# Gathers written out one by one on GpSimd, without index copies; the last block's row and sum in PSUM

**Profile.** How to read it: one execution, slowest core, us unless ns; L and a number is a source line. 1 busy time by engine, 2 the same in 40 slices (tenths; PEclk the granted TensorE clock), 3 DMA queues, 4 the chain that set the end, 5 groups by cost and what they waited for, 6 DMA issues and landing times.

```text
span 3650.4 us, 18653 instructions
## 1 busy us (share of the span) xinstructions
PE 1192.8 (33%) x4612; PEld 818.6 (22%) x4612; DVE 2758.2 (76%) x2783; ACT 170.6 (5%) x353; POOL 2365.1 (65%) x1170
## 2 busy tenths in 40 slices
PE   7999744553000242155630044244550000000000
PEld 3785631342000121122530022131450000000000
DVE  0120598775999878986859977997649998888888
ACT  1110100000000000100000000010000000000000
POOL 0020258784777885786836776578555678888886
PEclk9999977676555565576765576567775555555555
DMA  6336699997999999999968899899996899999998
GB/s 233 121 111 232 246 413 412 414 414 309 364 368 356 417 415 406 373 410 406 411 269 337 345 415 412 321 388 413 391 383 274 324 372 391 379 385 387 386 374 337
DMA packets 255040, 1287.99 MB, mean 353 GB/s; under 512 B 22784, under 2 KB 26880, under 8 KB 122496
## 3 DMA queue, kind: packets, MB, share of 16 engines
q0 software_dynamic: 147728, 1074.86, 73.5%
q1 hardware_dynamic: 107248, 212.37, 15.8%
HBM read 1285.05 MB, written 2.10 MB: 353 GB/s over the span
## 4 chain that ended last, share of the span: by engine, by line
DMA 33%; DVE 29%; PE 17%; issue 12%; POOL 6%; SPq 1%; ACT 1%; another core or an unknown queue 0%; POOLq 0%; DVEq 0%; PEldq 0%; ACTq 0%
DVE X L1046 20%; PE ps L625 8%; DMA HT<-in_peer_wq 6%; POOL ring L439 6%; DMA HT<-in_w_out 4%; PE ps L641 4%; PE ps L621 3%; DMA MT<-in_w_out 3%; DMA ring<-in_peer_v,cur 3%; DMA A<-in_peer_wq 3%; DMA PR<-in_peer_wq 3%; DMA ring<-in_peer_u,cur 2%; DMA PR<-in_w_uq 2%; DMA MT<-in_w_uq 2%; DMA PR<-in_w_out 2%
## 5 line engine op out<-in xcount | busy, mean ns | idle before, releaser
L439 POOL DMA_INDIRECT ring<-in_peer_v,cur x512 | 1107.9, 2164 | 507.1 <-DVE X L1046 331.9
L439 POOL DMA_INDIRECT ring<-in_peer_u,cur x512 | 1082.2, 2114 | 370.7 <-DVE dots L1040 193.1
L1040 DVE CUSTOM_DVE_ANT_0 kdup<-ring,H 128x2048 bf16<-128x2048 f32 x512 | 1174.4, 2294 | 183.0 <-DMA ring<-in_peer_u,cur 170.0
L1046 DVE SCALAR_TENSOR_TENSOR X<-ring,wgt,X 128x2048 f32<-128x2048 f32 x512 | 1204.7, 2353 | 133.2 <-DMA ring<-in_peer_v,cur 107.8
L604 PE MATMUL ps<-ident,H 128*128 128x128 f32 x144 | 29.2, 390 | 654.9 <-DVE H L876 653.8
L625 PE MATMUL ps<-PR,MT 128*128 128x512 f32 x240 | 165.7, 856 | 173.5 <-DMA PR<-in_w_out 100.6
L432 POOL COPY cur<-eidx 128x8 uint32 x128 | 143.2, 1119 | 93.5 <-DVE eidx L989 93.0
L621 PE MATMUL ps<-HT,PR 128*128 128x128 f32 x1024 | 160.8, 333 | 99.3 <-DMA PR<-in_peer_wq 96.7
L621 PEld LDWEIGHTS ps<-HT,PR 128*128 128x128 f32 x1024 | 156.6, 246 | 103.9 <-DMA PR<-in_peer_wq 95.6
L604 PEld LDWEIGHTS ps<-ident,H 128*128 128x128 f32 x144 | 26.6, 209 | 657.7 <-issue 657.7
L641 PE MATMUL ps<-HT,ring 128*128 128x256 f32 x768 | 169.9, 383 | 1.3 <-ACT PR L525 1.3
(11 more groups left out here) (177 smaller groups left out, 1350.3 us busy)
## 6 DMA issues: line engine op xcount, KB each, us to landing
ring<-in_w_in SPq DMA_DIRECT2D x18, 2048.0 KB, 9.1
PR<-in_peer_wq SPq DMA_DIRECT2D x32, 1024.0 KB, 30.1
PR<-in_w_out SPq DMA_DIRECT2D x24, 1024.0 KB, 40.6
ring<-in_w_out SPq DMA_DIRECT2D x8, 2048.0 KB, 8.0
A<-in_peer_wq SPq DMA_DIRECT2D x16, 1024.0 KB
A<-in_w_out SPq DMA_DIRECT2D x12, 1024.0 KB
HT<-in_peer_wq SPq DMA_DIRECT2D x8, 1024.0 KB
ring<-in_peer_u,cur POOLq DMA_INDIRECT x512, 11.9
```

Source lines behind the costliest of these rows:

```text
L439: pool.indirect_dma_start(ring[:, r, :], None, table, bass.IndirectOffsetOnAxis(cur[:, o, r:r + 1], 0)).then_inc(landed[r], 16)
L1040: V.tensor_tensor_reduce(out=junk, in0=ring[:, s % RING, :], in1=H[:, b, :], scale=1.0, scalar=0.0, op0=ALU.mult, op1=ALU.add, accum_out=t ...
L1046: V.scalar_tensor_tensor(out=X[:, b, :], in0=ring[:, s % RING, :], scalar=weight, in1=X[:, b, :], op0=ALU.mult, op1=ALU.add).then_inc(ring ...
```

**Starting point.**

- runs (3): 3647.42, 3649.43, 3647.42 us; median 3647.42
- profiled execution, span from first to last instruction: 3650.4 us
- busy, share of the span: DVE 2758.2 us (76%), POOL 2365.1 (65%), PE 1192.8 (33%), ACT 170.6 (5%)
- moved by DMA: 1287.99 MB, mean 353 GB/s

**Reference program.**

```python
def one_block(xb):                                  # 128 positions
    q = (xb @ w_q).reshape(BLOCK, PEER_HEADS, 2, PEER_HALF)
    s = jnp.einsum('thcd,hcnd->thcn', q, sub_keys)
    top_s, top_i = lax.top_k(s, PEER_TOPK)
    ...
    eidx = ...                                      # 8 heads x 16 experts for each position
    g = jax.nn.softmax(best_s, axis=-1)
    ue = u[eidx]                                    # rows of 2048 from a table of 16384
    ve = v[eidx]
    act = jax.nn.gelu(jnp.einsum('thkd,td->thk', ue, xb), approximate=False)
    return jnp.einsum('thk,thkd->td', (g * act), ve)
```

**Patch.** Two things change. First, POOL's gather loop is written out: 1024 gathers in a row, each reading its row numbers straight from `eidx`, with a constant in its wait. The tile `cur`, its 128 copies and their waits are gone, and so are the loops and the registers of the waits. Second, for the last block of layer 2, ACT copies the normalised row `H[:, 1, :]` and the residual `X[:, 1, :]` into PSUM in 8 instructions once the last routing is done; phase 6 then reads its second operand from PSUM (`last_h`), phase 7 keeps its running sum there (`last_x`), and the final norm of block 1 reads that sum.

```diff
--- before.py
+++ after.py
@@ -155,7 +155,6 @@
         gsum = sb("gsum", [P, 2, PEER_H])
         gate = sb("gate", [P, NB, SLOTS])
         eidx = sb("eidx", [P, NB, SLOTS], u32)
-        cur = sb("cur", [P, 2, 8], u32)
         dots16 = sb("dots16", [P, PEER_K])
         dots = sb("dots", [P, SLOTS])
         wgt = sb("wgt", [P, SLOTS])
@@ -215,6 +214,8 @@
 
         def bank(i, n=1, w=512):
             return ps[:, i * 512:(i + n - 1) * 512 + w]
+
+        last_h, last_x = bank(0, 4), bank(4, 4)
 
 
         x_loaded, gain_loaded, small_loaded = sem("x_loaded"), sem("gain_loaded"), sem("small_loaded")
@@ -243,10 +244,10 @@
                                                   sem("gexp_done"), sem("routed"))
         part_read = sem("part_read")
         heads_routed = sem("heads_routed")
-        idx_cur = sem("idx_cur")
         landed = [sem(f"landed{i}") for i in range(RING)]
         ring_free = sem("ring_free")
         dots_saved, dots_ready, gelu_ready = sem("dots_saved"), sem("dots_ready"), sem("gelu_ready")
+        lifted = sem("lifted")
         vec_step, act_step, pool_step = sem("vec_step"), sem("act_step"), sem("pool_step")
 
         gains = [norm_mix0, norm_ffn0, norm_mix1, norm_ffn1, norm_final]
@@ -423,21 +424,13 @@
 
             def gather(layer, b, table, phase):
 
-                with pool.Fori(0, PEER_H) as i:
-                    if phase == 0:
-                        pool.wait_ge(heads_routed, i + 1)
-                        pool.nop(nofuse=True)
-                    for o in range(2):
-
-                        nc.gpsimd.tensor_copy(cur[:, o, :], eidx[:, b, bass.ds(i * 16 + o * 8, 8)]).then_inc(idx_cur, 1)
-                        pool.wait_ge(idx_cur, i * 2 + (phase * 16 + o + 1))
-                        pool.nop(nofuse=True)
-                        for r in range(RING):
-
-                            pool.wait_ge(ring_free, i * 16 + (phase * SLOTS + o * 8 + r + 1))
-                            pool.nop(nofuse=True)
-                            pool.indirect_dma_start(ring[:, r, :], None, table,
-                                                    bass.IndirectOffsetOnAxis(cur[:, o, r:r + 1], 0)).then_inc(landed[r], 16)
+                for n in range(SLOTS):
+                    if phase == 0 and n % PEER_K == 0:
+                        pool.wait_ge(heads_routed, n // PEER_K + 1)
+                    pool.wait_ge(ring_free, phase * SLOTS + n + 1)
+                    pool.indirect_dma_start(ring[:, n % RING, :], None, table,
+                                            bass.IndirectOffsetOnAxis(eidx[:, b, n:n + 1], 0)
+                                            ).then_inc(landed[n % RING], 16)
 
             pool.wait_ge(w_used, sum(row[2] for row in LARGE))
             for layer in range(2):
@@ -586,11 +579,18 @@
                 copy_transposes("h3", b)
                 copy_queries("wq1", b)
                 gate_exp(1, b)
+            act.wait_ge(routed, 4)
+            for c in range(4):
+                nc.scalar.copy(bank(c), H[:, 1, c * CH:(c + 1) * CH]).then_inc(lifted, 1)
+            for c in range(4):
+                nc.scalar.copy(bank(4 + c), X[:, 1, c * CH:(c + 1) * CH]).then_inc(lifted, 1)
             act.wait_ge(ring_free, RING + 6 * SLOTS)
             squares(7)
             gelus(1, 1)
             act.wait_ge(ring_free, RING + 8 * SLOTS)
-            squares(8)
+            nc.scalar.activation(H[:, 1, :], last_x, ACT.Square, accum_out=stat[:, 0, 1:2]).then_inc(sq_done, 1)
+            act.wait_ge(var_ready, 9)
+            nc.scalar.activation(stat[:, 3, 1:2], stat[:, 2, 1:2], ACT.Sqrt).then_inc(root_ready, 1)
 
 
         @block.tensor
@@ -873,7 +873,8 @@
                              root_ready, n + 1)
                 dve.wait_ge(gain_loaded, 16 * gains_loaded(n))
                 for b in blocks:
-                    V.scalar_tensor_tensor(out=H[:, b, :], in0=X[:, b, :], scalar=stat[:, 5, b:b + 1],
+                    V.scalar_tensor_tensor(out=H[:, b, :], in0=last_x if n == 8 else X[:, b, :],
+                                           scalar=stat[:, 5, b:b + 1],
                                            in1=gain[:, :], op0=ALU.mult, op1=ALU.mult).then_inc(h_ready, 1)
                 dve.wait_ge(h_ready, norm_before(n + 1))
 
@@ -1037,13 +1038,15 @@
             def dot(b, phase, i, s, to):
                 dve.wait_ge(ring_free, i * PEER_K + (phase * SLOTS + s + RING))
                 dve.wait_ge(landed[s % RING], i * 32 + 16 * (phase * SLOTS // RING + s // RING + 1))
-                V.tensor_tensor_reduce(out=junk, in0=ring[:, s % RING, :], in1=H[:, b, :], scale=1.0, scalar=0.0,
+                V.tensor_tensor_reduce(out=junk, in0=ring[:, s % RING, :],
+                                       in1=last_h if phase == 6 else H[:, b, :], scale=1.0, scalar=0.0,
                                        op0=ALU.mult, op1=ALU.add, accum_out=to).then_inc(ring_free, 1)
 
             def weigh(b, phase, i, s, weight):
                 dve.wait_ge(ring_free, i * PEER_K + (phase * SLOTS + s + RING))
                 dve.wait_ge(landed[s % RING], i * 32 + 16 * (phase * SLOTS // RING + s // RING + 1))
-                V.scalar_tensor_tensor(out=X[:, b, :], in0=ring[:, s % RING, :], scalar=weight, in1=X[:, b, :],
+                acc = last_x if phase == 7 else X[:, b, :]
+                V.scalar_tensor_tensor(out=acc, in0=ring[:, s % RING, :], scalar=weight, in1=acc,
                                        op0=ALU.mult, op1=ALU.add).then_inc(ring_free, 1)
 
             def expert_dots(layer, b, phase, between=None):
@@ -1241,6 +1244,7 @@
                 expert_dots(b, 1 - b, 2 + 2 * b, paced(pieces, MIX_AT, finish=False))
                 expert_sum(1 - b, 3 + 2 * b, paced(pieces, OUT_AT))
             norm(7)
+            dve.wait_ge(lifted, 8)
             expert_dots(1, 1, 6)
             expert_sum(1, 7)
             norm(8)
```

**After the run.** New time over old: 0.985, so faster.

| | before | changed |
|---|---|---|
| median of the runs | 3647.42 us (4 runs, 3641.70 to 3649.43) | 3590.86 us (4 runs, 3589.75 to 3593.48) |
| span of the profiled execution | 3650.4 us | 3588.8 us |
| phase 6: first dot to first sum | 2952.3 to 3291.6 us | 2946.5 to 3256.5 us |
| phase 7: first sum to the squares behind it | 3291.6 to 3639.5 us | 3256.5 to 3577.9 us |

The changed kernel is faster: the ratio to the kernel before is 0.985, with a 95% interval of 0.9836 to 0.9864. Of the 61.6 us between the two spans, 55.8 us lie in phases 6 and 7 (631.3 instead of 687.1 us up to the end of the last sum) and 5.8 us ahead of them.

What follows compares the result with a forecast made beforehand. DMA engines or DVE bound phases 0 to 5, POOL's gather issue phases 6 and 7. Span 3650.4 us less 57 us there, 0 elsewhere, gave 3593 us; 3.0 us off for the median gave 3590 us, range 3568 to 3622 us.

Steps and rivals of the forecast that it cites:

- POOL was the limit of phases 6 and 7: Phases 6 and 7: POOL gets one turn per DVE instruction, a copy uses one; 2.72 us a gather in phase 7.
- The DMA pace: Phases 6 and 7 after the change: 2.485 us a gather at 422 GB/s, 248 gathers 616 us, ending at 3576 us.
- DVE's pace in phase 7: Phase 7 after the change: sums 2.50 us apart, ending at 3580 us, later than DMA, plus 2.5 us for unevenness.
- Operands in PSUM at no cost: Phases 6 and 7: DVE reading and writing PSUM was priced at no change against SBUF.
- Rival C: Phase 7: writing sums into PSUM is slow, 3.46 us a sum, so the kernel ends at 3732 us; chance 0.06.
- ACT's copies hidden: Before phase 6: ACT's eight copies into PSUM, 4.7 us from 2926.0 us, hidden by the last sums of phase 5.
- Phases 0 to 5 at zero: Phases 0 to 5: no gain from the change, with 10 us to either side.
- From the span to the time: Whole kernel: the runs' median was taken as 3.0 us under the span, so 3593 us of span gives 3590 us.
- A: Phases 6 and 7: DMA engines give only 398 GB/s, 2.635 us a gather, a gain of 27 us, 3621 us; chance 0.17.
- B: Phases 0 to 5 gain too, a fifth of the waiting, 42 us more, 3548 us; chance 0.09, in whole or half.
- D: POOL's gathers: no change, since issue time of straight instructions keeps the pace, needing 0.2 us more per gather; chance 0.04.
- E: Phases 6 and 7: PSUM doesn't free POOL, lock step without copies; 3590 us or up to 20 us later; counted in forecast's 0.64.

Runs made afterwards that it cites:

- e5: Kernel before with only the last block's normalised row copied into PSUM, so only phase 6's dots read PSUM; 3604.85 us, ratio 0.9906.
- e8: Kernel before with phase 7's sums replaced by a one-input row sum of the gathered buffer in SBUF; 3609.17 us, ratio 0.9921.
- e7: Kernel before with DVE working on 1024 of 2048 columns in phases 6 and 7, all in SBUF; 3582.14 us, ratio 0.9847.
- e4: Written-out gathers, all in SBUF, with an index copy before every 4 gathers in phases 6 and 7, against the kernel before; 3664.91 us, ratio 1.0069.
- e3: Changed kernel with DVE working on 1024 of 2048 columns in phases 6 and 7; 3587.21 us, ratio 0.9855 to the kernel before.
- e6: Changed kernel with phase 7's sums written out instead of in a hardware loop; 3591.56 us, ratio 0.985 to the kernel before.
- before_again: Kernel before, unchanged, run once more for its trace; 3647.57 us, ratio 0.9998.
- e1: Kernel before with gathers written out and no index copies, row and sum left in SBUF; 3593.21 us, ratio 0.9872.
- e9: Kernel before, gather loop and copies kept, with row and sum in PSUM and phase 7's sums written out; 3583.79 us, ratio 0.9831.

**Why the prediction was right.**

- **POOL was the limit of phases 6 and 7, one turn per DVE instruction, a copy for one turn.** Right, and shown: e5 and e8 tie it to DVE's second input in SBUF, e7 shows gathers short where DVE leaves gaps, e4 makes it worse with more copies. Over all 256 gathers the two phases took 2.68 us for each before (687.1 / 256) and 2.47 after (631.3 / 256).
- **The DMA pace, 2.485 us a gather.** Right: 422 GB/s for 575 us is the same 2.485 us. e3 and e7 show it as the floor. The first dot's offset, the 248 gathers and the tail were to end 624 us after the first dot (3576 - 2952.3); e3, in which DVE is out of the way, ends after 624.9 us. In the changed kernel DVE and the DMA engines are nearly level in phase 6: the prediction's 3258 us is 305.7 us after its first dot, measured were 310.0 us, and e3 with half of the work still took 308.4 us.
- **DVE's pace in phase 7, 2.50 us.** Right: the sums are 2.50 us apart, and e6 without the 0.145 us between them is 3.7 us faster. The sum had 630.2 us for the two phases with its 2.5 us for unevenness; measured 631.3.
- **Operands in PSUM at no cost.** Right. Dots took 2287 ns (2296 before), sums 2355 (2357). The Trainium skill (VectorE: DVE Perf Modes, The TRN2 errata) gives PSUM sources 62 cycles more than SBUF sources, by its clock an estimated 65 ns; with one of two inputs in PSUM neither row shows them, and the measurement decides. Rival C's unknown, the write into PSUM, is settled by the row of the sums.
- **ACT's copies hidden.** Right in effect; the time was off. They took 0.54 us each and ran from 2920.26 us, ahead of the 2926.0 us at which the last routing ended in the trace before. ACT's squares of `norm(7)` still found 14.88 us of idle time ahead of them.
- **Phases 0 to 5 at zero, 10 us to either side.** Right by its bounds. The two profiled executions show a gain of 5.8 us there, but over fourteen traces the written-out form starts phase 6 later by 6.5 us on the mean, some of which may be a difference between the jobs. The step looked only at who waits for gathers: those waits fell from 210.1 to 195.9 us between the two profiled executions, and the waits for what PE and ACT make rose from 201.4 to 206.6 us.
- **From the span to the time.** The step took the median as 3.0 us under the span. Where an execution's own time is known it is 1.8 us above its span (3590.58 and 3588.8 us), so the profiled execution of before was longer than any of its timed runs. This 4.8 us and the 4.2 us by which the forecast span (3593) was too long cancelled. Also, 687.1 us for phases 6 and 7 came from one trace. From before_again's trace (698.7 us, span 3651.1 us) the same working, 630.2 us for the two phases, would have given a gain of 68.5 us and a span near 3583 us, still inside the range. The mechanism is earned and so is the size within some 10 us; that the median came out within 1 us is in part luck.
- **The rivals.** A (398 GB/s as full use) fell by 422 GB/s over 575 us: a share of 0.97 was a queue that ran short, not one that was full. B, 42 us more from phases 0 to 5, fell by 414 GB/s at 1.02 in both traces and by the 5.8 us that came from there. C and D fell by the rows above. E was the one to look at: e1 shows that the lock step without copies gives the same two phases, so for phases 6 and 7 each half of the change suffices, and together they bring no more.

Of the kernels tried that leave no work out, e9 has the lowest median: the loop with its copies, PSUM, and the last sums written out. It is 5.4 us under the changed kernel with the same sums, and was not run beside the changed kernel itself.

**What to carry to other kernels.**

An engine whose issue instructions last as long as another engine's compute instructions may be waiting for its turn at memory, and not working: compare one such instruction beside a gap of the other engine with one beside its work. Then count turns, not microseconds; taking one small instruction out of nine, or moving one operand, are two ways to the same end, and the next limit (here 2.485 us per gather by DMA) tells beforehand that they do not add up. Where transfers share the DMA engines with loads that a chain waits for, issuing the former sooner may cost what it gains; the runs here leave that open.

**What the runs showed of the hardware.**

- An indirect DMA on POOL took 0.94 us beside a DVE instruction with one input in SBUF (row sum of 2048 elements, or a product with an operand in PSUM), and 2.1 to 2.2 us beside one with two inputs in SBUF. The Trainium skill's rule on two SBUF inputs (SBUF — State Buffer, Who interferes with whom) agrees with all of these runs; its inference in the same section that tensor_tensor does not hold off descriptor generation doesn't carry over to these gathers beside scalar_tensor_tensor and tensor_tensor_reduce; they read their row numbers from SBUF. No plain tensor_tensor was looked at beside a gather.
- DVE writing 128x2048 float32 into PSUM, with one operand read from there, took 2355 ns against 2357 in SBUF. ACT wrote 128x512 into PSUM in 0.54 us.
- The DMA engines gave 422 GB/s for 575 us of 8 KB rows gathered by row number from a table, on one core, with no other loads beside them.
